# Key groups read straight from PSUM by VectorE in the attention steps of an encoder layer

### What is the reference?

```python
h = _rmsnorm(x, pre_mix_g[l])
proj = h @ w_in[l]
q, k, v, gu, gv = jnp.split(proj, splits, axis=-1)
...
def _apply_rope(x, cos, sin):
    xf = x.astype(jnp.float32)
    x1, x2 = jnp.split(xf, 2, axis=-1)
    rot = jnp.concatenate([-x2, x1], axis=-1)
    return (xf * cos + rot * sin).astype(x.dtype)
...
s = jnp.einsum('bhiqd,bhikd->bhiqk', q_blk, k,
               preferred_element_type=jnp.float32) * scale
p = jax.nn.softmax(s, axis=-1)
w = p[:, :, 0] - lam * p[:, :, 1]
return jnp.einsum('bhqk,bhkd->bhqd', w.astype(v.dtype), v)
```

### What does the change do?

In the attention steps, all key groups but those of chunks 0 and 16 are no longer copied by ScalarE. VectorE's shuffle and cosine product read bank 7 of PSUM themselves, once the group's matmuls are done, and the cosine product counts `s_pe` up. Chunks 0 and 16, all queries and all value groups go as before.

```diff
@@ -641,9 +641,7 @@
                                 e.wait_ge(s_wv[k // 4], 32)
                             e.activation(wk[:, k, :], wk[:, k, :], AF.Copy, scale=g1c[:, k:k + 1]).then_inc(s_wvg, 1)
                 elif s < 31:
-                    if kind == "K":
-                        evict_raw("K", s + 1, i, 7)
-                    else:
+                    if kind == "V":
                         evict_values(s + 1, i, 7)
                 if s == 16 and u == 0:
                     o_rstd(7)
@@ -745,13 +743,18 @@
         def rope(kind, n, i, qc=0):
             no = rope_no(kind, n, i, qc)
             tb = (n + qc) % 2
-            src = kraw[no % 2]
-            e.wait_ge(s_pe, chunk_group(kind, n, i, qc) + 1)
+            direct = n not in (0, 16)
+            src = ps[:, 7, :] if direct else kraw[no % 2]
+            e.wait_ge(s_pg if direct else s_pe, chunk_group(kind, n, i, qc) + 1)
             if no:
                 e.wait_ge(s_rp, no)
             a = ra.up(e.stream_shuffle(rt2, src, PARTNER))
             e.wait_ge(s_tb, n + qc + 1)
-            ra.up(e.tensor_tensor(rt1, src, tabr[:, tb, 0, :], ALU.mult))
+            if direct:
+                e.tensor_tensor(rt1, src, tabr[:, tb, 0, :], ALU.mult).then_inc(s_pe, 1)
+                e.wait_ge(s_pe, chunk_group(kind, n, i, qc) + 1)
+            else:
+                ra.up(e.tensor_tensor(rt1, src, tabr[:, tb, 0, :], ALU.mult))
             e.wait_ge(s_ra, a)
             c = ra.up(e.tensor_tensor(rt2, rt2, tabr[:, tb, 1, :], ALU.mult))
             e.wait_ge(s_ra, c)
```

### What does the profiler show before the change?

How to read it: one execution, slowest core, us unless ns; L and a number is a source line. 1 busy time by engine, 2 the same in 40 slices (tenths; PEclk the granted TensorE clock), 3 DMA queues, 4 the chain that set the end, 5 groups by cost and what they waited for, 6 DMA issues and landing times.

```text
span 3162.3 us, 56700 instructions; the slowest of 8 cores (3142.9 to 3162.3 us)
## 1 busy us (share of the span) xinstructions
PE 2917.0 (92%) x20096; PEld 1446.5 (46%) x20096; DVE 1319.6 (42%) x2434; ACT 1360.9 (43%) x1771; POOL 224.8 (7%) x307
## 2 busy tenths in 40 slices
PE   2169799999999999999999999989799999999998
PEld 1024355455545554555555555544344444444443
DVE  4146655555555547534343434365212121211216
ACT  1014566666666666666666666653100000000012
POOL 1000000100110021101010000010000000000000
PEclk9679899999999999999999999999899999999999
DMA  9743256665646681353131313423842626253534
GB/s 198 152 108 90 54 137 125 130 142 127 144 113 139 95 139 26 74 91 75 38 75 38 75 38 64 94 92 137 147 80 40 108 52 107 54 94 67 93 94 160
DMA packets 71720, 308.73 MB, mean 98 GB/s; under 512 B 17440, under 2 KB 17568, under 8 KB 49824
## 3 DMA queue, kind: packets, MB, share of 16 engines
q0 software_dynamic: 31104, 165.95, 32.1%
q1 hardware_dynamic: 40352, 139.17, 14.5%
HBM read 447.92 MB, written 23.10 MB: 149 GB/s over the span
## 4 chain that ended last, share of the span: by engine, by line
PE 83%; DMA 7%; DVE 4%; issue 3%; ACT 2%; another core or an unknown queue 1%; POOL 0%; SPq 0%; DVEq 0%; ACTq 0%; POOLq 0%
PE ps L501 18%; PE ps L352 16%; PE ps L379 13%; PE ps L376 13%; PE ps L520 10%; PE ps L337 8%; DMA r_s<-sm 2%; DMA rows<-x_rows 2%; PE ps L460 2%; PE ps L465 2%; DMA tabr<-w_gu 1%; PE ps L298 1%; PE ps L382 1%; DMA x_s<-oacc 1%
## 5 line engine op out<-in xcount | busy, mean ns | idle before, releaser
L603 ACT ACTIVATE eb<-ps 128x1024 bf16<-128x1024 f32 x1024 | 990.9, 1022 | 300.3 <-PE ps L337 276.3
L850 DVE TENSOR_TENSOR oacc<-ps,oacc 128x387 f32<-128x387 f32 x720 | 326.6, 509 | 655.3 <-PE ps L352 637.1
L352 PE MATMUL ps<-kvb,eb 128*128 128x129 bf16 x8192 | 561.8, 221 | 18.1 <-DVE oacc L850 8.9
L352 PEld LDWEIGHTS ps<-kvb,eb 128*128 128x128 bf16 x8192 | 468.6, 98 | 238.7 <-issue 236.3
L337 PE MATMUL ps<-qt,kvb 64*128 64x512 bf16 x2048 | 315.0, 384 | 15.4 <-ACT eb L603 12.8
L684 ACT ACTIVATE sgt<-ps 128x512 f32<-128x512 f32 x44 | 26.3, 597 | 515.4 <-PE ps L501 515.4
L376 PE MATMUL ps<-xc,rows 128*128 128x512 bf16 x1024 | 241.2, 379 | 0.0
L379 PE MATMUL ps<-wk,xc 128*128 128x512 bf16 x1024 | 241.2, 379 | 0.0
L379 PE MATMUL ps<-wv,xc 128*128 128x512 bf16 x960 | 230.6, 383 | 6.1 <-issue 3.2
L376 PE MATMUL ps<-xc,wk 128*128 128x512 bf16 x960 | 227.6, 380 | 0.0
L550 ACT ACTIVATE krope<-ps 128x512 f32<-128x512 f32 x144 | 85.8, 597 | 238.2 <-PE ps L376 123.2
(11 more groups left out here) (211 smaller groups left out, 2883.8 us busy)
## 6 DMA issues: line engine op xcount, KB each, us to landing
xc<-x_t POOLq DMA_DIRECT2D x128, 512.0 KB, 10.2
rows<-x_rows SPq DMA_DIRECT2D x64, 1024.0 KB, 8.7
oacc<-w_down POOLq DMA_DIRECT2D x8, 2048.0 KB, 23.0
tabr<-w_gu POOLq DMA_DIRECT2D x15, 1024.0 KB, 8.3
krope<-w_gu POOLq DMA_DIRECT2D x15, 1024.0 KB, 8.2
eb<-w_gu POOLq DMA_DIRECT2D x14, 1024.0 KB, 8.1
stage<-cos_s SPq DMA_DIRECT2D x64, 128.0 KB
stage<-sin_s SPq DMA_DIRECT2D x64, 128.0 KB
```

What stands on the lines that cost most here:

```text
L352: ins = e.matmul(ps[:, b, c:c + 129], eb[:, B % 2, i, a * 128:(a + 1) * 128], vb[:, s % 2, 2 * half + i, h, 0:129], start=first and a % 3 ...
L603: e.activation(eb[:, B % 2, i, :], ps[:, 2 * i:2 * i + 2, :].rearrange("p a b -> p (a b)"), AF.Exp, scale=0.125).then_inc(s_ex, 1)
L850: e.tensor_tensor(dst, ps[:, 4 + i, 0:w], dst, ALU.add).then_inc(s_oa, 1)
```

### How fast was the old version?

| | before |
|---|---|
| time, 3 runs | median 3506.41 us (3152.17, 3506.41, 3667.94) |
| the profiled execution | 3164.15 us |
| span of its slowest core | 3162.3 us (8 cores: 3142.9 to 3162.3) |
| TensorE (PE) busy | 2917.0 us, 92% |
| VectorE (DVE) busy | 1319.6 us, 42% |
| ScalarE (ACT) busy | 1360.9 us, 43% |
| GpSimd (POOL) busy | 224.8 us, 7% |
| granted TensorE clock, mean | 0.971 to 0.974 of full speed |

### What was expected?

The prediction took TensorE to bound the kernel, waiting for bank 7 of PSUM: 120 key groups x 0.45 = 54 us, nothing given back, on an undisturbed 3158 us makes 3212 us (1.7% slower), range 3178 to 3240.

### What happened to the run time?

Run time went up by 1.0%.

| | before | after |
|---|---|---|
| executions | 3150.36, 3152.17 us | 3177.90, 3180.91, 3181.30, 3184.27, 3188.01 us |
| ratio after / before | | 1.0101 (95%: 1.0085 to 1.0117) |
| span of the profiled slowest core | 3162.3 us | 3186.2 us |
| ScalarE instructions | 1771 | 1651 |
| ScalarE busy | 1360.9 us | 1301.4 us |

The change makes the kernel 1.0% slower, about 32 us (27 to 37). The 120 copies are gone from ScalarE, with 59.5 us of its busy time, and the time went up all the same. (By their lengths the copies are 120 x 0.60 = 72 us, but each overlapped the exponential behind it by 0.10 us: in the kernel before, the copy ended at 1534.37 and the exponential began at 1534.27.)

What follows compares the result with a forecast made beforehand.

Steps and rivals of the forecast that it cites:

- the bank is the path: Attention steps: TensorE is busy all the time and may begin the next projection group only when bank 7 has been read.
- the copies taken from ScalarE: ScalarE: 120 copies of 0.60 us go away, with no gain claimed, because ScalarE limits nothing here.
- the value groups: V groups in bank 7: they keep their ScalarE copy, so no loss was counted for them.
- 120 groups pay alike: Key groups of both passes: each of the 120 was charged the same 0.45 us, 54 us in all.
- nothing is given back: TensorE between key groups: no idle time in which to catch up, so all 54 us stay.
- 0.45 us for each group: Bank 7 at each key group: TensorE goes on at about 1535.40 instead of 1534.95, 0.45 us later.
- The two VectorE operations: Reads of bank 7: from about 1533.79, shuffle 0.73 us, then cosine product 0.68 to 0.69, ending at 1535.21.
- The handoff to TensorE: From the cosine product's end to TensorE: 0.20 us, as from ScalarE's copy to the shuffle.
- The danger named for the other side: Shuffle from PSUM slower by 0.15 us in 120 groups: 3230 us; slower by over 2% had chance 0.35.

### Why the prediction had the direction right and the size too large

**The cause.** TensorE bounds the attention steps and works through one PSUM bank (bank 7) for all projection groups. The change lets that bank go only after two VectorE operations, 1.58 us after the scores (the matmuls of queries with keys) that follow a key group, instead of one ScalarE copy, 0.81 us after them. TensorE loses 0.27 us in each of 120 key groups: 32 us, the measured 1.0101 (1.0085 to 1.0117). When one VectorE copy freed the bank, with ScalarE's copy gone as well, the ratio was 0.9993; when the old kernel merely signalled the bank free after a shuffle that read SBUF, it was 1.0164; with a third operation ahead it was 1.0322. In all of these the loss follows the moment at which the bank is free, and nothing else that was varied: free at 0.93 us after the scores it cost nothing, at 1.58 it cost 0.27 us a group, at 1.75 0.44 and at 2.22 0.90 to 0.93, each time what lies beyond about 1.31.

**What held.** The forecast that the bank is the path, that the copies taken from ScalarE (59.5 us of its busy time) are worth nothing, and that the value groups, which keep their copy, pay nothing: all borne out. So was the forecast that 120 groups pay alike, with at least 55 of 60 key groups of the first pass at the same 3.54 us from scores to scores as those of the second. That nothing is given back held within some microseconds: the gaps of the first pass vary by 11 us from one execution to the next, and against kernels in which TensorE did not wait there, 2 of the change's 16 us were missing in the first pass, and 9 of 56 with a third operation ahead of the release.

**The step that failed: 0.45 us for each group.** The forecast added up how much later TensorE would come back to the bank, and multiplied it by 120. Where it put 0.45 us, 0.27 were measured, and 3212 us (1.7% slower) became 3178 to 3188 us. It put the end of VectorE's two operations, shuffle and product with the cosine table, at 1.65 us after the scores and TensorE's weight load for the next group at 1.84; measured were 1.58 and 1.69. The pieces of it:

- The two VectorE operations were added at full length, 0.73 + 0.69 = 1.42 us. They overlap: the product starts 0.63 us after the shuffle, and both are done in 1.30 us, 0.12 less. This could have been read before: in the old kernel's timeline the same pair started at 1534.57 and 1535.20, 0.63 us apart with a shuffle of 0.73. The distance from start to start is the price of an operation whose successor does not wait for it; only the last one costs its full duration. The Trainium skill, "VectorE: DVE Perf Modes", section "The DRAIN you can't avoid", says of an instruction behind another on this engine that "A next op that is not held starts earlier", where held means kept until the engine's pipeline is empty; the traces of this case agree, with 0.10 us of overlap between the shuffle and the product, while an operation that waits for the product (the sine product at 1551.34, behind an end at 1551.17) starts 0.17 us after it.
- The handoff to TensorE was set at 0.20 us (0.19 in the sum), taken from ScalarE's copy to VectorE's shuffle. From VectorE to TensorE's weight load it was 0.11 to 0.12 us in every kernel in which TensorE waited. A handoff between other engines was the wrong row. This is 0.08 us of the 0.18.
- VectorE began 0.28 us after the scores, not 0.23, which took 0.05 us of that back; and of the 0.30 us by which the weight load came later (1.69 against 1.39), 0.03 did not reach the next scores, because the first matmul started 0.03 us behind a load that had waited and 0.06 behind one that had not. Together: 0.45 - 0.12 - 0.08 + 0.05 - 0.03 = 0.27.

**The danger named for the other side** was a shuffle that reads PSUM more slowly than SBUF by 0.15 us, a size for which no row spoke. From 1300 to 2060 us it took 735 ns in the median from PSUM and 735 from SBUF before. The Trainium skill, "Perfetto Trace Analysis", section "Optimizing Scalar/DVE Operations", gives a VectorE operation an overhead of about 60 ns on SBUF and about 125 ns on PSUM. Estimated from that page alone, two reads of PSUM would add 0.13 us to a group and 16 us to the kernel. The traces do not show it for these shapes: 735 against 735 ns for the shuffle, 672 against 675 ns for the product with the table, so the measurement decides and the term is nothing.

### What carries over to other kernels?

Where one PSUM bank feeds the engine that bounds the kernel, the figure to work out is how long after a fixed matmul the bank must be free (here 1.31 us after the scores' start, an estimate: 1.58 less the 0.27 that a release at 1.58 cost; nothing between 0.93 and 1.58 was tried) and when the last reader ends; an operation taken off an engine that nothing waits for is worth nothing, and one more operation ahead of the release costs its full start-to-start time once that slack is used. Free the bank with a single read and do the rest from SBUF: by ScalarE or by VectorE, either was in time here. Measure such a wait by the period of the bounding engine, not by its idle time or busy share.

### What did the runs show of the hardware?

- Moving 128x512 f32 out of PSUM takes ScalarE 0.60 us and VectorE 0.69 us; with the wait for the last matmul the bank was released at 0.81 and at 0.93 us after the scores' start, and both were free of cost.
- VectorE pays nothing measurable for reading PSUM instead of SBUF in a shuffle or a product of 128x512 f32: medians of 735 and 735 ns, and of 672 and 675 ns.
- Two VectorE operations with no wait between them overlap by 0.08 to 0.10 us: a product starts 0.63 us behind a shuffle of 0.73, a product 0.59 us behind a product of 0.67 (1535.20 and 1535.79 in the kernel before), and a shuffle 0.64 us behind a shuffle of 0.73.
- From the end of the VectorE operation that frees the bank to TensorE's weight load it took 0.11 to 0.12 us; from the end of ScalarE's copy to VectorE's shuffle it took 0.20 us.
- A wait of TensorE of 0.27 us at each key group barely shows in its idle time: in 400 us its busy time fell by 3.3 us, its matmuls by 1.8%.
